# Second attention block: the turns of the probabilities done two steps at a time, with a ring of four and another bank for the turned values

**Profile.** One profiled execution on the slowest core, in us unless ns is written; L12 is line 12 of the kernel. 1 busy time (PEld: TensorE's weight loads), 2 busy tenths in 40 slices (PEclk: granted clock), 3 DMA queues, 4 the chain that ended last, 5 costly groups with the idle time before them and its releaser, 6 DMA issues. The chain is left out here.

```text
span 4178.1 us, 49886 instructions
## 1 busy us (share of the span) xinstructions
PE 3749.1 (90%) x17244; PEld 2990.7 (72%) x17244; DVE 1785.5 (43%) x3304; ACT 1303.3 (31%) x2355; POOL 1304.8 (31%) x777
## 2 busy tenths in 40 slices
PE   6877579688999999499999999998798999999897
PEld 4666556377888887378888888887686777768576
DVE  4555543424333323445555656565404233232332
ACT  3555423201011101245555555555301202020210
POOL 2110020013333332156555565655332221213031
PEclk8888589898999999699999999999898999999998
DMA  3111100122111110332443222520412111102051
GB/s 111 41 25 25 32 24 11 66 85 62 45 50 45 50 50 13 93 42 50 46 53 51 39 38 38 38 35 16 145 62 101 36 55 30 60 25 70 27 175 65
DMA packets 218590, 221.97 MB, mean 53 GB/s; under 512 B 12912, under 2 KB 174960, under 8 KB 218496
## 3 DMA queue, kind: packets, MB, share of 16 engines
q1 hardware_dynamic: 194160, 153.11, 16.9%
q10 hardware_dynamic: 24336, 67.64, 4.8%
HBM read 178.72 MB, written 33.62 MB: 51 GB/s over the span
## 5 line engine op out<-in xcount | busy, mean ns | idle before, releaser
L1191 POOL TENSOR_SCALAR even_probs<-even_probs,even_stat 128x128 f32<-128x128 f32 (+7 forms) x256 | 442.1, 1734 | 330.8 <-DVE even_stat L1568 330.8
L502 PE MATMUL ps<-all_u_hi,even_w_hi 128*128 128x512 f32 x1024 | 426.3, 416 | 24.7 <-POOL even_w_lo L1183 24.7
L506 PE MATMUL ps<-all_u_hi,even_w_lo 128*128 128x512 f32 x1024 | 403.2, 394 | 0.0
L505 PE MATMUL ps<-all_u_lo,even_w_hi 128*128 128x512 f32 x1024 | 400.9, 392 | 0.0
L455 POOL CAST odd_w_hi<-odd_w_raw 128x1024 fp32r<-128x1024 f32 x80 | 89.4, 1117 | 895.1 <-PE ps L502 686.7
L1573 DVE TENSOR_TENSOR even_probsT_lo<-ps,even_probsT_hi 128x512 fp32r<-128x512 f32 (+3 forms) x384 | 213.3, 556 | 280.2 <-ACT even_probsT_hi L1422 278.4
L502 PE MATMUL ps<-all_u_hi,odd_w_hi 128*128 128x512 f32 x768 | 305.5, 398 | 5.6 <-DVE ret_yT L2577 3.7
L505 PE MATMUL ps<-all_u_lo,odd_w_hi 128*128 128x512 f32 x768 | 303.2, 395 | 0.0
L506 PE MATMUL ps<-all_u_hi,odd_w_lo 128*128 128x512 f32 x768 | 303.1, 395 | 0.0
L1413 ACT ACTIVATE even_probs<-even_probs,even_stat 128x128 f32<-128x128 f32 (+7 forms) x256 | 199.1, 778 | 315.1 <-DVE even_stat L1562 315.1
L502 PEld LDWEIGHTS ps<-all_u_hi,even_w_hi 128*128 128x128 f32 x1024 | 194.5, 190 | 59.3 <-POOL even_w_lo L1183 25.1
(11 more groups left out here) (395 smaller groups left out, 8571.3 us busy)
## 6 DMA issues: line engine op xcount, KB each, us to landing
even_w_raw<-in_even_w_in_dram SPq DMA_DIRECT2D x64, 512.0 KB, 8.5
odd_w_raw<-in_odd_w_in_dram SPq DMA_DIRECT2D x48, 512.0 KB, 3.8
mlp_w_raw<-in_w_up_dram SPq DMA_DIRECT2D x32, 512.0 KB, 4.0
mlp_w_raw<-in_w_down_dram SPq DMA_DIRECT2D x32, 512.0 KB, 3.7
scratch_h<-residual SPq DMA_DIRECT2D x2, 4096.0 KB, 17.3
even_bias<-scratch_negc ACTq DMA_DIRECT2D x16, 512.0 KB, 6.7
scratch_yt<-even_yT ACTq DMA_DIRECT2D x32, 256.0 KB, 2.0
we_y_raw<-scratch_yt ACTq DMA_DIRECT2D x16, 512.0 KB, 4.3
```

Source lines behind the costliest of these rows:

```text
L502: ins = nc.tensor.matmul(dst, lh, rh, start=first, stop=False)
L505: nc.tensor.matmul(dst, lh, rl, start=False, stop=False)
L506: return nc.tensor.matmul(dst, ll, rh, start=False, stop=last)
L1191: nc.gpsimd.tensor_scalar(PB[g % 2][:, at], PB[g % 2][:, at], inv[:, s:s + 1], None, ALU.mult)\
```

**Old kernel.**

- median of three runs: 4183.62 us (4183.0 to 4185.79)
- profiled execution: 4179.88 us, span 4178.1 us
- PE busy over the span: 3749.1 us (90%)
- DVE, ACT, POOL busy: 1785.5 (43%), 1303.3 (31%), 1304.8 (31%)
- L1288, PE, the turns of the probabilities: 1152 transposes, 196.4 us, first at 1807.7 us, last at 2957.6 us
- L1422, ACT, hi halves of the turned blocks: x384, 185.4 us
- L1573, DVE, lo halves of the turned blocks: x384, 213.3 us

**Computes.**

```python
def forgetting_attention(q, k, v, log_f):        # q,k,v: (B,S,H,hd)
    scale = hd ** -0.5
    c = jnp.cumsum(log_f, axis=1).transpose(0, 2, 1)
    for i in range(S // BLOCK):
        q0, e = i * BLOCK, (i + 1) * BLOCK
        s = jnp.einsum('bqhd,bkhd->bhqk', q[:, q0:e], k[:, :e]) * scale
        s = s + c[:, :, q0:e, None] - c[:, :, None, :e]
        p = jax.nn.softmax(jnp.where(causal, s, NEG), axis=-1)
        outs.append(jnp.einsum('bhqk,bkhd->bqhd', p, v[:, :e]))

def even_layer(x, g_norm, w_in, b_f, w_out):
    z = rms_norm(x, g_norm) @ w_in               # q, k, v, gate of both kinds
    ...
    ya = forgetting_attention(hA(qa), hA(ka), hA(va), log_f)
    yb = dilated_attention(hB(qb), hB(kb), hB(vb))
    y = jnp.concatenate([ya * jax.nn.silu(ga), yb * jax.nn.silu(gb)], axis=-1)
    return x + y @ w_out
```

**Change tried.** The turns of steps n and n+1 are both done at the start of the even step n, on all three engines that handle them. The ring of the turned blocks gets a fourth place. The next pair's values are turned in PSUM bank 1, the second bank of the first score buffer, at the third and fifth step of the last group; the first scores that reach into that bank wait for the values to have been read.

```diff
@@ -1072,7 +1072,7 @@
         offs = [[sum(ws[:i]) for i in range(HALF_TILES)] for ws in widths]
         PB = [sb(f"probs{g}", [P, sum(widths[g])]) for g in range(2)]
 
-        RING = 3
+        RING = 4
         PTH, PTL = (sb(name, [P, RING, HALF], FR) for name in ("probsT_hi", "probsT_lo"))
 
         VS = sb("v_hi_lo", [P, 2, TT, P], FR)
@@ -1100,9 +1100,7 @@
             g = steps[n][0]
             return g, n - first[g]
 
-        def bank_of(n):
-
-            return 0 if n == first[3] + 3 else n % 2
+        VBANK = ps[:, 1, :]
 
         def columns(n):
             g, j = steps[n]
@@ -1126,7 +1124,7 @@
         def halves_ended(n):
             return [e // 4 for e in eighths_at(n) if e % 4 == 3]
 
-        V_AT = {first[3] + 2: 0, first[3] + 3: 1}
+        V_AT = {first[3] + 2: 0, first[3] + 4: 1}
 
         SPLIT_ACT = {first[1] + 7: (0, 0), first[2]: (0, 1), first[2] + 2: (0, 2),
                      first[3] + 5: (1, 0), first[3] + 6: (1, 1), first[3] + 7: (1, 2)}
@@ -1239,7 +1237,7 @@
                         pe.wait_ge(dense_out.sem, dense_out.at(ND * pair + 6))
                     for c in range(4):
                         t = 4 * g + c
-                        last = nc.tensor.transpose(T[bank][:, c * P:c * P + P], VN[:, t * P:t * P + P], ident[:])
+                        last = nc.tensor.transpose(bank[:, c * P:c * P + P], VN[:, t * P:t * P + P], ident[:])
                     last.then_inc(v_turned.sem, 1)
 
                 def scores(kind, pair, g, i, more):
@@ -1254,6 +1252,8 @@
                     if qt in (4, 5) and hh == 0:
 
                         pe.wait_ge(dense_out.sem, dense_out.at(ND * pair + {4: 6, 5: 7}[qt]))
+                        if qt == 4:
+                            pe.wait_ge(v_out_dve.sem, v_out_dve.at(2 * pair + 2))
                     if qt in (4, 5) and hh == 1 and more:
                         pe.wait_ge(dense_out.sem, dense_out.at(ND * (pair + 1) + {4: 2, 5: 3}[qt]))
                     at = slice(qt * P, qt * P + P)
@@ -1275,17 +1275,12 @@
 
                     if n == 0:
                         pe.wait_ge(v_out_dve.sem, v_out_dve.at(2 * pair + 2))
-                    if n in (first[3] + 3, first[3] + 4):
-
-                        pe.wait_ge(probs_out_dve.sem, probs_out_dve.at(NP * pair + n))
-                    elif n == first[3] + 5 and more:
-                        pe.wait_ge(v_out_dve.sem, v_out_dve.at(2 * (pair + 1) + 2))
-                    elif not (isinstance(pair, int) and NP * pair + n < 2):
+                    if not (isinstance(pair, int) and NP * pair + n < 2):
                         pe.wait_ge(probs_out_dve.sem, probs_out_dve.at(NP * pair + n - 1))
                     for i, qt in enumerate(tiles_of(g)):
                         if qt >= j:
                             at = offs[g % 2][i] + j * P
-                            last = nc.tensor.transpose(T[bank_of(n)][:, i * P:i * P + P], PB[g % 2][:, at:at + P],
+                            last = nc.tensor.transpose(T[n % 2][:, i * P:i * P + P], PB[g % 2][:, at:at + P],
                                                        ident[:])
                     last.then_inc(probs_turned.sem, 1)
 
@@ -1305,15 +1300,14 @@
 
                 def attend(kind, nxt, it, left):
                     for n in range(NP):
-                        turn(it, n, nxt)
+                        if n % 2 == 0:
+                            turn(it, n, nxt)
+                            turn(it, n + 1, nxt)
                         if n in V_AT and nxt:
                             g = V_AT[n]
-                            if g == 0:
-
-                                pe.wait_ge(probs_out_dve.sem, probs_out_dve.at(NP * it + n))
-                            else:
+                            if g:
                                 pe.wait_ge(v_out_dve.sem, v_out_dve.at(2 * (it + 1) + 1))
-                            turn_v(it + 1, g, 1)
+                            turn_v(it + 1, g, VBANK)
                         for g, i in scored(n):
                             if g:
                                 scores(kind, it, g, i, nxt)
@@ -1340,8 +1334,8 @@
                         pe.wait_ge(dense_out.sem, dense_out.at(n - 3))
                     for piece in range(4):
                         eighth(0, 4 * n + piece, ps[:, n % 4, :])
-                turn_v(0, 0, 0)
-                turn_v(0, 1, 1)
+                turn_v(0, 0, T[0])
+                turn_v(0, 1, T[1])
                 pe.wait_ge(dense_out.sem, dense_out.at(ND))
                 pe.wait_ge(step_pool.sem, step_pool.at(2))
                 for i in range(HALF_TILES):
@@ -1382,7 +1376,7 @@
 
                         act.wait_ge(v_moved.sem, v_moved.at(pair))
                     act.wait_ge(v_turned.sem, v_turned.at(2 * pair + g + 1))
-                    rows = T[bank].rearrange("p (t c) -> p t c", c=P)
+                    rows = bank.rearrange("p (t c) -> p t c", c=P)
                     at = slice(4 * g, 4 * g + 4)
                     nc.scalar.activation(VS[:, 0, at, 0:SB_DIM], rows[:, :, 0:SB_DIM], ACT.Copy)
                     nc.scalar.activation(VS1[:, at, SB_DIM:P], rows[:, :, SB_DIM:P], ACT.Copy).then_inc(v_out_act.sem, 1)
@@ -1419,7 +1413,7 @@
                     if not (isinstance(pair, int) and NP * pair + n < RING):
 
                         act.wait_ge(av_done.sem, av_done.at(NP * pair + n - RING + 1))
-                    nc.scalar.activation(PTH[:, n % RING, c0:HALF], T[bank_of(n)][:, c0:HALF], ACT.Copy)\
+                    nc.scalar.activation(PTH[:, n % RING, c0:HALF], T[n % 2][:, c0:HALF], ACT.Copy)\
                         .then_inc(probs_out_act.sem, 1)
 
                 def part_out(pair, g):
@@ -1448,9 +1442,11 @@
                         for g in range(GROUPS - 1):
                             if n == ends[g] + 2:
                                 part_out(it, g)
-                        probs_hi(it, n)
+                        if n % 2 == 0:
+                            probs_hi(it, n)
+                            probs_hi(it, n + 1)
                         if n in V_AT and nxt:
-                            v_hi(it + 1, V_AT[n], 1)
+                            v_hi(it + 1, V_AT[n], VBANK)
                         early = n in SPLIT_ACT and scored(n)
                         if not early:
                             for g, i in scored(n):
@@ -1497,8 +1493,8 @@
                         split_of(0, hh, i)
                 for n in range(4, ND):
                     take_half(0, n, n % 4)
-                v_hi(0, 0, 0)
-                v_hi(0, 1, 1)
+                v_hi(0, 0, T[0])
+                v_hi(0, 1, T[1])
                 for i in range(HALF_TILES):
                     expo(0, 0, i)
                 each_pair(act, attend)
@@ -1570,7 +1566,7 @@
                 def probs_lo(pair, n):
                     c0 = columns(n)
                     dve.wait_ge(probs_out_act.sem, probs_out_act.at(NP * pair + n + 1))
-                    nc.vector.tensor_tensor(PTL[:, n % RING, c0:HALF], T[bank_of(n)][:, c0:HALF],
+                    nc.vector.tensor_tensor(PTL[:, n % RING, c0:HALF], T[n % 2][:, c0:HALF],
                                             PTH[:, n % RING, c0:HALF].bitcast(F32), ALU.subtract)\
                         .then_inc(probs_out_dve.sem, 1)
 
@@ -1608,9 +1604,11 @@
                         for g in range(GROUPS - 1):
                             if n == ends[g] + 2:
                                 whole_out(it, g)
-                        probs_lo(it, n)
+                        if n % 2 == 0:
+                            probs_lo(it, n)
+                            probs_lo(it, n + 1)
                         if n in V_AT and nxt:
-                            v_lo(it + 1, V_AT[n], 1)
+                            v_lo(it + 1, V_AT[n], VBANK)
                         steps_at(n, bounded)
                         if n in GATE_DVE:
                             gate(it, GATE_DVE[n])
@@ -1624,8 +1622,8 @@
                 for hh in range(2):
                     for i in range(2):
                         split_of(0, hh, i)
-                v_lo(0, 0, 0)
-                v_lo(0, 1, 1)
+                v_lo(0, 0, T[0])
+                v_lo(0, 1, T[1])
                 for i in range(HALF_TILES):
                     bounded(kinds[0], 0, 0, i)
                     inverse(0, 0, i)
```

**After the run.** New time over old: 0.9953, so close to no change.

| | before | after |
|---|---|---|
| median on the same chip | 4183.62 us (4179.57 to 4185.79, 5 runs) | 4163.68 us (4161.27 to 4165.42, 5 runs) |
| ratio, 95% interval | 1 | 0.9953 (0.9938 to 0.9967) |
| span of the profiled execution | 4178.1 us | 4163.4 us |
| one pair of heads, fox, steady | 73.27 us | 72.19 us |
| one pair of heads, dil, steady | 71.80 us | 70.46 us |

What follows compares the result with a forecast made beforehand. TensorE was taken to bound the stage while a next pair's projection fills it, so only waiting would go: 6 + 2 - 1 = 7 us, hence 4176.5 us, between 4168 and 4185 with 8 chances in 10.

Steps and rivals of the forecast that it cites:

- waiting goes only at the values' turns, about 6 us: At the values' turns, TensorE stops over two banks shared by three tiles, 7.4 us; an own bank returns about 6.
- There is no price per series to be saved: On TensorE, each further transpose and a single one both cost 0.11 us, so fewer series save nothing.
- The last pair: Last group of the last pair, nothing to fill TensorE: undoing the bank sharing gives some 2 us.
- the 1 us that doing the turns together was to cost there: Last pair: scores leave PSUM one lo subtraction later in short groups, costing perhaps 0.5 us twice.
- The way to the other side: Late scores use up GpSimd's margin; long groups of 16 pairs lose 19 us, less 7: 4196 us; slower by over 0.2%: 0.10.

**Why the prediction was wrong.**

The forecast was 7 us, the measured gain 20 us (4183.62 to 4163.68 us). The direction was right and the place in part; the sum was not.

**The main cause.** Before, TensorE stopped in each pair of heads around the start of its last group. VectorE came late there: its lo half of the second step stood behind the gate's multiplication, which took 2.30 us, and the turn of the values, the scores and the sum of the group before all hung on that lo half. That the stops root in VectorE's lateness is shown by moving the gate's multiplication three steps later in the kernel before and nothing else: 4170.50 us against 4181.69. It is the length of the multiplication, and not its place alone: in the fifteenth pair of the kernel before, where GpSimd ran nothing beside it, it took 1.22 us, and the way from the old group's last weighing of the values to the new group's first was 2.73 us instead of 3.42, with nothing moved.

About a third of the gain came from giving the turned values a bank of their own: with that alone the kernel took 4176.93 us against 4183.94. The rest came with the turns in pairs. They shorten the way between the two weighings by 0.69 us in a pair of dilated heads (dil; from 3.42 to 2.73 us like for like) and by 0.31 us in a pair with the forget gate (fox; from 3.15 to 2.84); the bank alone leaves it as it was. By an estimate from these distances that is some 7 us over the first 14 pairs, next to 7 us for the bank, 3 to 5 us for the series of transposes saved and some 1 us more in the last pair.

**How pairing removes the stop.** It does two things at once: the lo half comes ahead of the multiplication, and TensorE has another turn to do, 0.46 us, while VectorE and ScalarE finish the old group. With the lo half put back behind the multiplication in the kernel after, a pair of heads took only 0.1 to 0.3 us more, so VectorE's order is not needed for most of the gain. Moving the multiplication in the kernel before, without pairs, gives 0.83 (fox) and 0.94 us (dil) a pair, so the pairs are not needed for it either. Each by itself removes most of the same stop. The shares of the two in the kernel after do not add up and are not settled beyond this.

**The step that failed: waiting goes only at the values' turns, about 6 us.** The sum took the idle time ahead of the values' turns, 7.4 us, for all the waiting there was, and put nothing for the stop ahead of the last group's first weighing. TensorE was shown busy 149.40 of 150 us, and that weighing's own row shows no idle time, only 0.50 us instead of 0.39. But the trace of the kernel before does show the stop, at the weight load ahead of the weighing: 0.48 us in the stretch shown, and 7.3 us in all before the weighings from 1880 to 2860 us. With the stops at the values' turns taken away alone it grew to 17.9 us; after the whole change it is 1.9 us.

**The bank's own 7 us came out near the forecast in part by luck.** Of the 7.4 us, 3.8 were ahead of the first turn of values. One stop of 1.73 us among them fell in a single pair, in which VectorE had waited 2.72 us for a DMA; with the bank alone VectorE waited 2.3 us for it. The others, up to 0.25 us in each of seven pairs, did not come back with the bank but moved to the weighing, which still came 3.42 us behind the last one. The 0.44 us that the bank did bring in such a pair lie behind that weighing, at the second turn of values and the turn of probabilities ahead of it: the way to the group's third weighing fell from 5.99 to 5.55 us.

**"There is no price per series to be saved"** put at nothing a term that is small but not nothing. Six series of transposes more in each pair of heads cost 0.10 to 0.18 us, so by an estimate the twelve saved are worth 0.2 to 0.36 us a pair, 3 to 5 us of the 20. The distances that the forecast compared are given to 0.01 us, and a single transpose's came out as 0.11 us with nothing left over; 0.02 to 0.03 us a series is at the edge of what they can show.

**The last pair** was to give 2 us less 1 us; in the profiled executions it gave 2.5 (73.6 to 71.1 us). It took 72.2 us with the bank alone and 72.1 with the multiplication moved alone, one execution each, so it is not shown that the shared banks were what held it; the 1 us that doing the turns together was to cost there did not show.

**The way to the other side**, a slower kernel because scores leave PSUM later and use up GpSimd's margin at the long groups, did not come. TensorE's idle time before turns that GpSimd ended is 14.2 us after, where it was 14.0 before. The line by form after (busy us, mean ns, idle us before and what ended it):

```profile
L1283 PE MATMUL ps<-all_ident,even_probs 128*128 128x128 f32 x1152 | 165.2, 281 | 16.7 <-POOL even_probs L1189 14.2 <-DVE even_probsT_lo L1569 1.6
```

**What to carry to other kernels.**

Where an engine is shown busy all the time, measure the period of the loop and the distance from start to start at each place where another engine hands over; the idle time of the products shows a part of the stops, that of the weight loads another, and taking one away can move it to the next wait of the same chain. When a resource seems to be what makes an engine wait, look what the engine that should free it was doing: here one instruction in VectorE's queue, moved three steps, brought 11 us without any new buffer. Doing two handovers together gives the slower engines a longer stretch of the faster one's work to hide behind, provided that the ring is deep enough: with three places in place of four the same pairs cost 81 us over the kernel before, in one run.

**What the runs showed of the hardware.**

The gate's multiplication on VectorE, with two inputs in SBUF, took in the dil pairs 2.30 us before, 2.09 us with one lo half put behind it in the kernel after, 1.49 us after, and 1.22 us when it was moved three steps later. In the first three cases it started while GpSimd's subtraction for the projection weights ran, and ended 1.09 us after that had ended: 2453.87 and 2452.78 before, 2447.28 and 2446.19 after, 2447.08 and 2445.99 in the run with the lo half behind it. With no operation of GpSimd beside it, it took 1.22 us, in the kernel before too (at 2882.49). So it seems to have stood still until GpSimd was done.

The Trainium skill says in "SBUF — State Buffer", section "Who interferes with whom", that a VectorE instruction with two SBUF inputs contends with a GpSimd instruction that reads SBUF, and in its section "SBUF: two separate sides" that whichever starts first holds the shared ports for its whole length. For the subtraction the traces agree, by the 1.09 us in all three kernels. For GpSimd's multiplication by the inverse sums, which reads SBUF too, they do not: in the kernel before, VectorE's multiplication of the result by the gate, both inputs in SBUF, ran from 2910.90 to 2911.58 inside one of GpSimd (2909.25 to 2911.77) and took 0.68 us, as it did at 2956.20 with no GpSimd operation beside it. So the standstill is shown here for the subtraction alone.
